# Second layer's attention by pairs of units, on half arrays

**Trace summary.** How to read it: one execution, slowest core, us unless ns; L and a number is a source line. 1 busy time by engine, 2 the same in 40 slices (tenths; PEclk the granted TensorE clock), 3 DMA queues, 4 the chain that set the end, 5 groups by cost and what they waited for, 6 DMA issues and landing times.

```text
span 2115.7 us, 29817 instructions
## 1 busy us (share of the span) xinstructions
PE 2109.3 (100%) x10874; PEld 1803.4 (85%) x10874; DVE 1299.0 (61%) x1561; ACT 1009.2 (48%) x1329; POOL 3.9 (0%) x9
## 2 busy tenths in 40 slices
PE   9999999999999999999999999999999999999999
PEld 8888888888888888888888888888888888888887
DVE  5664565567666677644445677567667666664443
ACT  6554554544444444444444566554444444443333
POOL 0000000000000000000000000000000000000000
PEclk9999999999999999999999999999999999999999
DMA  7665555666666656656666544565666666666664
GB/s 248 209 179 170 168 171 177 181 189 180 196 188 187 190 179 193 193 190 190 190 192 193 173 130 129 179 186 175 200 187 181 195 187 189 188 189 194 192 195 164
DMA packets 206265, 390.69 MB, mean 185 GB/s; under 512 B 12860, under 2 KB 17772, under 8 KB 206188
## 3 DMA queue, kind: packets, MB, share of 16 engines
q1 hardware_dynamic: 203884, 387.45, 60.3%
q10 hardware_dynamic: 2304, 2.20, 0.3%
HBM read 387.48 MB, written 2.11 MB: 184 GB/s over the span
## 4 chain that ended last, share of the span: by engine, by line
PE 98%; DVE 1%; ACT 1%; issue 0%; DVEq 0%; ACTq 0%
PE ps L1125 47%; PE ps L1115 31%; PE ps L1121 16%; PE ps L1221 1%; PE ps L1320 0%; PE ps L1273 0%; PE ps L1284 0%; PE ps L1301 0%; PE ps L1338 0%; PE ps L1339 0%; ACT prs L746 0%; PE ps L1292 0%; ACT whi L562 0%; DVE wlo L836 0%; PE ps L1390 0%
## 5 line engine op out<-in xcount | busy, mean ns | idle before, releaser
L836 DVE TENSOR_TENSOR wlo<-raw,whi 128x1024 fp32r<-128x1024 f32 x376 | 458.7, 1224 | 430.0 <-ACT whi L562 429.8
L1115 PE MATMUL ps<-hs,whi 128*128 128x512 f32 x2832 | 709.2, 392 | 0.0
L562 ACT ACTIVATE whi<-raw 128x1024 fp32r<-128x1024 f32 x378 | 399.9, 1060 | 499.8 <-PE ps L1125 488.4
L842 DVE TENSOR_TENSOR wlo<-raw,whi 128x1024 fp32r<-128x1024 f32 x352 | 425.5, 1223 | 282.4 <-ACT whi L569 282.3
L569 ACT ACTIVATE whi<-raw 128x1024 fp32r<-128x1024 f32 x352 | 371.4, 1061 | 468.6 <-PE ps L1121 468.4
L1115 PEld LDWEIGHTS ps<-hs,whi 128*128 128x128 f32 x2832 | 509.6, 189 | 91.3
L1121 PEld LDWEIGHTS ps<-hs,wlo 128*128 128x128 f32 x2816 | 384.1, 190 | 27.5
L1121 PE MATMUL ps<-hs,wlo 128*128 128x256 f32 x2816 | 392.6, 282 | 0.0
L1125 PE MATMUL ps<-whi,gs 128*128 128x512 f32 x1408 | 348.6, 389 | 0.0
L1125 PEld LDWEIGHTS ps<-whi,gs 128*128 128x128 f32 x1408 | 263.9, 188 | 54.6
L1125 PE MATMUL ps<-whi,hs 128*128 128x512 f32 x1088 | 277.8, 397 | 0.7 <-ACT whi L562 0.7
(11 more groups left out here) (150 smaller groups left out, 879.9 us busy)
## 6 DMA issues: line engine op xcount, KB each, us to landing
raw<-in_ffn_w_up SPq DMA_DIRECT2D x352, 512.0 KB, 3.7
raw<-in_ffn_w_down SPq DMA_DIRECT2D x176, 512.0 KB, 4.7
raw<-in_fox_w_in SPq DMA_DIRECT2D x98, 512.0 KB, 3.9
raw<-in_swa_w_in SPq DMA_DIRECT2D x40, 512.0 KB, 3.6
raw<-in_fox_w_out SPq DMA_DIRECT2D x32, 512.0 KB, 3.8
raw<-in_swa_w_out SPq DMA_DIRECT2D x32, 512.0 KB, 3.7
xk<-in_x SPq DMA_DIRECT2D x8, 256.0 KB, 5.8
out_x<-xk SPq DMA_DIRECT2D x8, 256.0 KB, 4.2
```

The source lines that it names most:

```text
L562: act.activation(whi[slot][:, :], raw[slot][:, :], ACT.Copy).then_inc(hi_ready, 1)
L836: tt(wlo[slot][:, :], raw[slot][:, :], whi[slot][:, :].bitcast(F32), ALU.subtract).then_inc(lo_ready, 1)
L842: tt(wlo[slot][:, :], raw[slot][:, :], whi[slot][:, :].bitcast(F32), ALU.subtract).then_inc(lo_ready, 1)
L1115: return pe.matmul(ps[:, bank, :], whi[slot][:, c:c + P], moving.rearrange("p h t -> p (h t)"), start=first, stop=last)
```

**Starting point.**

| measure | value |
|---|---|
| time, median of 3 | 2117.19 us (2116.92 to 2117.29) |
| profiled execution: time, span | 2117.55 us, 2115.7 us |
| TensorE busy (matmul) | 2109.3 us, 100% |
| VectorE busy | 1299.0 us, 61% |
| ScalarE busy | 1009.2 us, 48% |
| TensorE's share of the chain that ended last | 98% |
| granted TensorE clock | 1.0 |

**Reference program.**

```python
# layer 0: forgetting attention + gated MLP; layer 1: sliding window + gated MLP
D_MODEL, SEQ, DEPTH, CHUNK = 2048, 256, 2, 64
SWA_Q_HEADS, SWA_KV_HEADS, SWA_HEAD_DIM = 32, 4, 64

def sliding_window_sink_attention(q, k, v, sinks):
    ...
    qc = q.reshape(b, nc, CHUNK, hkv, g, d)
    kw = jnp.concatenate([shift_chunks(kc, n) for n in range(SWA_WIN_CHUNKS - 1, -1, -1)], axis=2)
    vw = jnp.concatenate([shift_chunks(vc, n) for n in range(SWA_WIN_CHUNKS - 1, -1, -1)], axis=2)
    logits = jnp.einsum('bcqkgd,bcjkd->bckgqj', qc, kw).astype(jnp.float32) * scale
    ...
    m = jnp.maximum(jnp.max(logits, axis=-1, keepdims=True), sink)
    p = jnp.exp(logits - m)
    denom = jnp.sum(p, axis=-1, keepdims=True) + jnp.exp(sink - m)
    p = (p / denom).astype(v.dtype)
    out = jnp.einsum('bckgqj,bcjkd->bcqkgd', p, vw)
    return out.reshape(b, s, hq, d)

def swa_mixer(h, w_in, q_g, k_g, sinks, w_out):
    proj = h @ w_in
    q, k, v = jnp.split(proj, [SWA_Q, SWA_Q + SWA_KV], axis=-1)
    q = rope(rms_norm(q.reshape(b, s, SWA_Q_HEADS, SWA_HEAD_DIM), q_g), pos)
    k = rope(rms_norm(k.reshape(b, s, SWA_KV_HEADS, SWA_HEAD_DIM), k_g), pos)
    v = v.reshape(b, s, SWA_KV_HEADS, SWA_HEAD_DIM)
    o = sliding_window_sink_attention(q, k, v, sinks)
    return o.reshape(b, s, SWA_Q) @ w_out
```

**Patch.** The eight products of a pair of units, which share one key head, now stand in a row. A score product uses 64 partitions, that is half of the rows of the array, and writes bank 4 or 5 by the half; a product with V uses 64 columns of the array and writes 64 partitions of bank 7. The zeros beside the keys and V, their memsets and the second copy of the keys' and V's columns go. Maxima, sinks and the split of the result run once for a pair, exponentials and transposes still once for a unit. The pairs start four slots apart (two in the last chunk), and the scores of a pair wait until the exponentials of both units of the pair before have read the banks.

```diff
-        kz = rg("kz", [P, SWA_KV, 2, T])
-        vb = rg("vb", [P, 3, SWA_KV, 3 * SWA_D])
+        kz = rg("kz", [P, SWA_KV, T])
+        vb = rg("vb", [P, 3, SWA_KV, SWA_D])
...
-                for c in range(1, SWA_CHUNKS):
-                    for i in range(4):
-                        u, at = 4 * (c - 1) + i, slot - (8 * c + 12 + (2 * i if c < SWA_CHUNKS - 1 else i))
-                        before += {1: [("ex2", u), ("pn2", u)], 4: [("oh2", u)]}.get(at, [])
-                        after += {0: [("S2", u)], 2: [("PT2", u)], 3: [("PV2", u)]}.get(at, [])
+                for m in range(SWA_GROUPS):
+                    c, i = m // 2 + 1, m % 2
+                    at = slot - (8 * c + 12 + (4 if c < SWA_CHUNKS - 1 else 2) * i)
+                    before += {1: [("ex2", 2 * m), ("pn2", 2 * m)], 2: [("ex2", 2 * m + 1), ("pn2", 2 * m + 1)],
+                               5: [("oh2", m)]}.get(at, [])
+                    after += {0: [("S2", m)], 2: [("PT2", 2 * m)], 3: [("PT2", 2 * m + 1)], 4: [("PV2", m)]}.get(at, [])
...
+        def out_half(m, h):
+
+            return oT[:, 2 * m:2 * m + 2, h, :].rearrange("p f (c t) -> p f c t", c=4)
+
+        def out_acc(m):
+
+            return ps[:, 7, :].rearrange("p (c f t) -> p f c t", c=4, f=2)
...
@@ -736,21 +730,22 @@
                     act.activation(oT[:, n, 0, :], ps[:, head_bank(n), 0:T], ACT.Copy).then_inc(a_oh, 1)
                 elif kind == "ex2":
 
-                    r, b = n % 4, unit_bank(n)
-                    act.wait_ge(s_nm, n + 1)
-                    act.wait_ge(g_zero, 2)
+                    r = n % 4
+                    act.wait_ge(s_nm, n // 2 + 1)
+                    act.wait_ge(g_zero, 1)
                     if n >= 4:
                         act.wait_ge(s_pt, n - 3)
                     for e in range(4):
                         keys = CHUNK if n % 2 == 0 and e < 2 else P
-                        act.activation(prs[:, r, e, 0:keys], ps[:, b, e * P:e * P + keys], ACT.Exp,
+                        c0 = P * (2 * (n % 2) + e // 2)
+                        act.activation(prs[:, r, e, 0:keys], ps[:, 4 + e % 2, c0:c0 + keys], ACT.Exp,
                                        bias=nms[:, r, e:e + 1], accum_out=lss[:, r, e:e + 1])
-                    act.wait_ge(s_sd, n + 1)
+                    act.wait_ge(s_sd, n // 2 + 1)
                     act.activation(ess[:, r, :], sds[:, r, :], ACT.Exp).then_inc(s_ex, 1)
                 elif kind == "PT2":
                     act.wait_ge(s_pt, n + 1)
                     if n >= 2:
-                        act.wait_ge(s_pv, n - 1)
+                        act.wait_ge(s_pv, n // 2)
                     act.activation(pTs[:, n % 2, :, :], ps[:, 6, :].rearrange("p (e r) -> p e r", e=4),
...
@@ -813,12 +808,7 @@
         def _(pool):
 
             pool.wait_ge(unit_done, U_SWA)
-            pool.memset(vb[:, :, :, 0:SWA_D], 0.0)
-            pool.memset(vb[:, :, :, 2 * SWA_D:3 * SWA_D], 0.0)
-            pool.memset(prs[:, :, 0:2, CHUNK:P], 0.0)
-            pool.memset(kz[0:SWA_D, :, 1, :], 0.0).then_inc(g_zero, 1)
-            pool.wait_ge(g_zero, 1)
-            pool.memset(kz[SWA_D:P, :, 0, :], 0.0).then_inc(g_zero, 1)
+            pool.memset(prs[:, :, 0:2, CHUNK:P], 0.0).then_inc(g_zero, 1)
 
 
         @block.vector
...
                     tt(oT[:, n, 1, :], ps[:, head_bank(n), 0:T], oT[:, n, 0, :].bitcast(F32), ALU.subtract).then_inc(v_ol, 1)
                 elif kind == "S2":
 
-                    r, b, g = n % 4, unit_bank(n), n // 2
-                    skip = nsk[:, None, g, :].to_broadcast([P, 2, 2])
-                    two = lambda buf: buf[:, r, :].rearrange("p (c a) -> p c a", c=2)
+                    r = 2 * (n % 2)
+                    skip = nsk[:, None, n, :].to_broadcast([P, 4, 2])
+                    four = lambda buf: buf[:, r:r + 2, :].rearrange("p u (c a) -> p (u c) a", a=2)
                     dve.wait_ge(s_s, n + 1)
-                    dve.reduce_max(mxs[:, r, :], ps[:, b, :].rearrange("p (e k) -> p e k", e=4), AX_X).then_inc(s_mx, 1)
+                    if n >= 2:
+                        dve.wait_ge(s_ex, 2 * n - 2)
+                    dve.reduce_max(four(mxs).rearrange("p c a -> p a c"), ps[:, 4:6, :].rearrange("p a (c k) -> p a c k", c=4),
+                                   AX_X).then_inc(s_mx, 1)
                     dve.wait_ge(s_mx, n + 1)
                     dve.wait_ge(v_sink, 2)
-                    dve.scalar_tensor_tensor(two(nms), two(mxs), -1.0, skip, ALU.mult, ALU.min).then_inc(s_nm, 1)
+                    dve.scalar_tensor_tensor(four(nms), four(mxs), -1.0, skip, ALU.mult, ALU.min).then_inc(s_nm, 1)
                     dve.wait_ge(s_nm, n + 1)
-                    tt(two(sds), two(nms), skip, ALU.subtract).then_inc(s_sd, 1)
+                    tt(four(sds), four(nms), skip, ALU.subtract).then_inc(s_sd, 1)
                 elif kind == "pn2":
...
@@ -1302,22 +1295,20 @@
                     pe.matmul(ps[:, b, P:T], vt[:, 1, c:c + FOX_D], pT[:, n % 4, T:3 * P], start=False, stop=True).then_inc(p_pv, 1)
                 elif kind == "S2":
 
-                    g, b = n // 2, unit_bank(n)
-                    pe.wait_ge(w_qe, g + 1)
+                    pe.wait_ge(w_qe, n + 1)
                     pe.wait_ge(a_kz, 1)
-                    pe.wait_ge(g_zero, 2)
-                    if n >= 2:
-                        pe.wait_ge(s_ex, n - 1)
-                    for i in range(2):
-                        c = 2 * (n % 2) + i
+                    if n:
+                        pe.wait_ge(s_ex, 2 * n)
+                    for c in range(4):
                         k0 = key_start(c)
-                        if c:
-                            keys = kz[:, g // 2, :, k0:k0 + P]
-                            o = ps[:, b, i * T:i * T + T].rearrange("p (a k) -> p a k", a=2)
-                        else:
-                            keys = kz[:, g // 2, :, None, 0:CHUNK].to_broadcast([P, 2, 2, CHUNK])
-                            o = ps[:, b, 0:T].rearrange("p (a r k) -> p a r k", a=2, r=2)
-                        last = pe.matmul(o, q_chunks(g)[:, c, :, :].rearrange("p f t -> p (f t)"), keys, start=True, stop=True)
+                        for a in range(2):
+                            half = slice(SWA_D * a, SWA_D * (a + 1))
+                            o = ps[:, 4 + a, c * P:(c + 1) * P]
+                            keys = kz[half, n // 2, k0:k0 + P]
+                            if c == 0:
+                                keys = kz[half, n // 2, None, 0:CHUNK].to_broadcast([SWA_D, 2, CHUNK])
+                                o = o.rearrange("p (r k) -> p r k", r=2)
+                            last = pe.matmul(o, q_chunks(n)[half, c, :, :].rearrange("p f t -> p (f t)"), keys, start=True, stop=True)
                     last.then_inc(s_s, 1)
                 elif kind == "PT2":
                     pe.wait_ge(s_pn, n + 1)
@@ -1327,16 +1318,15 @@
                         last = pe.transpose(ps[:, 6, e * P:(e + 1) * P], prs[:, n % 4, e, :], ident[:, :])
                     last.then_inc(s_pt, 1)
                 elif kind == "PV2":
-                    pe.wait_ge(s_ptc, n + 1)
+                    pe.wait_ge(s_ptc, 2 * n + 2)
                     pe.wait_ge(a_v, 1)
                     if n:
                         pe.wait_ge(s_ol, n)
-                    g, b = n // 2, 7
-                    for i in range(2):
-                        w = (0, 0, 1, 2)[2 * (n % 2) + i]
-                        o = ps[:, b, i * P:(i + 1) * P]
-                        pe.matmul(o, vb[:, w, g // 2, SWA_D:3 * SWA_D], pTs[:, n % 2, 2 * i, :], start=True, stop=False)
-                        last = pe.matmul(o, vb[:, w, g // 2, 0:2 * SWA_D], pTs[:, n % 2, 2 * i + 1, :], start=False, stop=True)
+                    for c in range(4):
+                        w = (0, 0, 1, 2)[c]
+                        for a in range(2):
+                            last = pe.matmul(ps[SWA_D * a:SWA_D * (a + 1), 7, c * P:(c + 1) * P], vb[:, w, n // 2, :],
+                                             pTs[:, c // 2, 2 * (c % 2) + a, :], start=True, stop=True)
                     last.then_inc(s_pv, 1)
 
```

More of the change, by code:

```diff
@@ L411, in head_bank @@
             return 4 + h % 2
-        def unit_bank(u):
-            return 4 + u % 2
         def key_start(c):
@@ L693, in step @@
                     if n == 0:
-                        act.wait_ge(g_zero, 2)
-                        kzp = kz[:, :, :, :].rearrange("p (f h) a t -> p f h a t", h=2)
+                        kzp = kz[:, :, :].rearrange("p (f h) t -> p f h t", h=2)
                         for half in range(2):
                             src = ps[SWA_D * half:SWA_D * half + SWA_D, 0, :].rearrange("p (f t) -> p f t", f=2)
-                            act.activation(kzp[0:SWA_D, :, half, 0, :], src, ACT.Copy)
-                            last = act.activation(kzp[SWA_D:P, :, half, 1, :], src, ACT.Copy)
```

(15 more changed lines are left out.)

**Forecast.** The prediction took TensorE, busy throughout, to bound the kernel. From 2117.2 us it took 9.3 us saved on products, added 2.4 us for shape changes and 1.2 us for a wait: 2111.5 us, range 2106 to 2122.

**Effect.** The edit hardly moved the run time (-0.21%).

The kernel after takes 2112.80 us, the kernel before 2117.19 us: 4.4 us less, a ratio of 0.9979 (95% interval 0.9973 to 0.9986).

What follows compares the result with a forecast made beforehand.

Steps and rivals of the forecast that it cites:

- the saving on TensorE: Attention products in TensorE's queue: 9.3 us saved over eight pairs, less 2.4 us for changes of the array's shape.
- the cost of the new order: Order by pairs: one added wait of 1.2 us, in the last pair, before its scores.
- Halves run side by side: Score and V stages: instructions alternating between array halves overlap, about nine steps of 0.10 us, 0.90 us a stage.
- The size of that saving: Score and V stages: 1.16 us a pair, 9.3 us in all, before 2.4 us for shape changes.
- changes of the array's shape: TensorE's queue: three changes a pair, each put at 0.1 us (an estimate), 2.4 us in all.
- the cost before: Attention products of the kernel before: scores 1.36 us plus V 1.60 us, 2.96 us a pair, 23.7 us in all.
- The split between scores and V: Saving per pair from half-array products: 0.46 us on scores and 0.70 us on V.
- The new wait: Last pair's scores wait until both banks are read: ScalarE needs 7.5 us against TensorE's 6.3 us; 1.2 us added once.
- The way to the other side: Score and V stages: halves run one after the other, kernel loses 5.5 us, takes 2122.7 us; chance of slower 0.20.

**Why the forecast held in its direction and missed in its terms.**

The forecast was 2111.5 us in a range of 2106 to 2122 us, with TensorE's queue as the bound; measured were 2112.80 us, 0.21% under the kernel before. That the forecast lies within 1.3 us of it is in part luck: it put the saving on TensorE 2.4 us too low and the cost of the new order 3.8 us too low (1.2 us for 5.0 us), and the two largely cancel. The gain is the difference of two larger terms. The products on half arrays save 9.3 us: with the same order by pairs and whole-array products over zeros the kernel took 2122.14 us. The order by pairs costs 5.0 us of that: that kernel is as much over the kernel before (2117.16 us beside it), and its TensorE waits three times, 5.3 us in all, for normalised probabilities (exponentials divided by their sum). So the main cause of the 4.4 us is half-array products that run side by side, with about half of their worth lost in a new wait behind VectorE.

**Halves run side by side: held.** Forecast was that products on the two halves of the array overlap if they alternate. With the same instructions but all of one half first, the kernel took 2120.60 us, 7.8 us more, and the stages went from 1.03 and 1.09 us to 1.51 and 1.64 us. Shorter instructions alone would not have cared about the order. Weight loads that alternation hides would not be enough either: on whole arrays a score instruction of 256 columns held the queue for 0.19 us (1.54 us for eight) and a V instruction of 128 columns for 0.11 us (1.78 us for sixteen), so 128 columns by themselves take about 0.08 us, and sixteen in turn 1.3 us (an estimate), more than the 1.03 and 1.09 us measured. The Trainium skill, TensorEngine Tiling (Array Packing), Key Properties, says that different tiles can load weights and multiply in parallel; the trace agrees: at the start of the score stage two instructions are in work with the halves alternating, and one with one half first.

**The size of that saving: too small.** Forecast were 9.3 us less 2.4 us for changes of the array's shape, 6.9 us net; measured were 9.3 us net. The stages after came out close: 0.90 us each and 0.3 us a pair for the shapes were forecast, 2.1 us together, and measured were 1.03 and 1.09 us and about 0.1 us at the entry (the stage begins 1.01 us after the first `wlo` product, where transposes begin 0.92 us after it). The mis-sized term was the cost before. Read from a stage's start to the next unlike stage's start, a pair's products took 2.96 us; in a row they took 3.32 us (1.78 for V, 1.54 for the scores), because the last instructions of a stage reach into the next one, which then runs longer: the eight `whi` products behind the scores of before took 2.03 us to the next start (1230.23 to 1232.26), those of a slot without attention's products take 1.81 us (1233.47 to 1235.28 after). For eight pairs the difference of 0.36 us is 2.9 us. The line of the kernel before that ends the 2.03 us:

```profile
1232.26 1.07 PE L1125 MATMUL ps<-wlo,hs 128*128 128x512 f32 x4
```

**The split between scores and V: wrong.** Forecast was more for V (0.70 us a pair) than for the scores (0.46 us). With V alone on halves the kernel took 2117.53 us, so V is worth 4.6 us and the scores 4.7 us. V's stage itself was 0.76 us shorter there (1.02 us for 1.78), but the whole-array scores behind it took 0.11 us longer (1.65 us for 1.54), which goes away only when the scores move to halves as well. The split therefore holds for this order of the two steps; scores alone on halves were not run.

**The new wait: in the wrong place and too small.** Forecast was one wait of 1.2 us, in the last pair, where the scores must find both banks read. That wait is not in the kernel after (with the second pair one slot earlier it appears, with 0.66 us). The sum behind it added the exponential (0.37 us) and the read of its sum (0.20 us) to 0.57 us each; in ScalarE's timeline one exponential starts 0.34 us after the other:

```profile
1297.07 0.35 ACT L741 ACTIVATE prs<-ps,nms 128x128 f32<-128x128 f32 x1
1297.31 0.19 ACT L741 ACTIVATION_READ_ACCUMULATOR prs<-ps,nms 128x1 f32 x1
1297.41 0.35 ACT L741 ACTIVATE prs<-ps,nms 128x128 f32<-128x128 f32 x1
```

So eight take at most 2.7 us and not 4.6 us. What came instead are three waits of 1.7 us at the transposes of a second unit. The forecast followed each pair's own chain on ScalarE and did not lay it beside what else the same slots give to VectorE: the order by pairs puts the second unit's normalisation behind the rotations of the next q, 3.7 us of work (1219.52 to 1223.2). With the second pair one slot earlier, and nothing else changed, the three waits were gone and the kernel took 2108.89 us.

**The way to the other side: did not happen.** It needed halves that run one after the other, 1.60 us a stage, and gave 2122.7 us. With all of one half first the stages took 1.51 and 1.64 us, so they were priced about right. The total was not: the kernel's 2120.60 us hold three waits of 4.6 us at the transposes, where the forecast had 1.2 us, so the products themselves cost less than forecast.

**What to carry to other kernels.**

Products that fill half of the array are worth having in the array's halves where TensorE is the bound, if their instructions alternate between the halves; without the alternation 7.8 of the 9.3 us were gone here. When stages are regrouped, write down for each slot the full order of every engine, not only the chain that moves: here one slot of distance between two pairs was worth 3.9 us. Price a stage by a run of the same instructions, or by whole periods of slots, and not by the start of an unlike stage behind it.

**What the runs showed of the hardware.**

- Plain float32 on half arrays: sixteen instructions of 128 columns took 1.09 us (64 rows) and 1.03 us (64 columns) alternating, and 1.64 and 1.51 us with one half first. Halves by rows and by columns behave alike.
- A change of the array's shape went with about 0.1 us: 1.65 us against 1.54 us for the same scores behind V on halves and behind V on whole arrays, and 1.01 us against 0.92 us from the start of the `wlo` products to a stage on halves and to whole-array transposes. From halves back to the projection no such cost shows: the `whi` products took 1.95 us to the next start behind scores on halves (1230.61 to 1232.56) and 2.04 us behind scores on the whole array (1233.48 to 1235.52).
- An exponential on 128 columns with its sum takes a step of 0.34 us on ScalarE, though its two records last 0.35 and 0.19 us.
